# The first expert group of two mixture layers is routed and gathered in two pairs of experts instead of all four at once

**Trace summary.** The page is one execution under the profiler, slowest core; times in us unless marked ns, Lnnn a source line. Parts: engine busy times, 40 slices in busy tenths (PEclk is TensorE's granted clock), DMA queues, the critical chain, the costliest instruction groups (busy, mean ns, idle before and its releaser), DMA issues.

```text
span 1601.6 us, 29232 instructions
## 1 busy us (share of the span) xinstructions
PE 1424.7 (89%) x12036; PEld 1215.5 (76%) x12036; DVE 937.2 (59%) x1799; ACT 611.2 (38%) x1033; POOL 43.7 (3%) x45
## 2 busy tenths in 40 slices
PE   8998876689978665899999799999999998999998
PEld 6866433257654332699997479999999998899998
DVE  5665111158651111676667877666766668876666
ACT  5461110045611000444432364444444446754443
POOL 0000000001000000030000000000000000000000
PEclk9998988889989888999999999999999999999999
DMA  9946999996479999955463425455555453564510
GB/s 387 390 177 276 407 428 429 426 426 267 178 303 415 429 428 427 424 220 210 171 226 138 151 105 203 170 205 186 188 206 207 168 221 139 191 230 175 207 53 27
DMA packets 33071, 408.94 MB, mean 255 GB/s; under 512 B 3616, under 2 KB 5792, under 8 KB 8656
## 3 DMA queue, kind: packets, MB, share of 16 engines
q1 hardware_dynamic: 30528, 404.34, 63.6%
q10 hardware_dynamic: 2448, 3.24, 0.6%
HBM read 406.50 MB, written 1.06 MB: 254 GB/s over the span
## 4 chain that ended last, share of the span: by engine, by line
PE 71%; DMA 15%; DVE 7%; ACT 4%; issue 1%; POOL 0%; SPq 0%; POOLq 0%; DVEq 0%; ACTq 0%
PE bank L2155 15%; DMA ring<-stream 15%; PE bank L2077 10%; PE bank L2078 9%; PE bank L2081 9%; PE bank L690 3%; PE bank L1820 3%; PE bank L1852 2%; PE bank L1738 2%; PE bank L639 2%; PE bank L2288 2%; PE bank L696 2%; PE bank L668 1%; PE bank L1872 1%; PE bank L430 1%
## 5 line engine op out<-in xcount | busy, mean ns | idle before, releaser
L550 ACT ACTIVATE unit_hi<-ring 128x1024 fp32r<-128x1024 f32 x320 | 336.6, 1062 | 409.7 <-PE bank L2081 232.4
L555 DVE TENSOR_TENSOR unit_lo<-ring,unit_hi 128x1024 fp32r<-128x1024 f32 x320 | 391.3, 1231 | 151.2 <-ACT unit_hi L550 150.9
L2077 PE MATMUL bank<-near_both,unit_hi 128*128 128x256 f32 x1344 | 315.3, 277 | 0.0
L2078 PE MATMUL bank<-near_both,unit_hi 128*128 128x256 f32 x1344 | 314.4, 277 | 0.0
L2078 PEld LDWEIGHTS bank<-near_both,unit_hi 128*128 128x128 f32 x1344 | 252.7, 188 | 0.0
L2077 PEld LDWEIGHTS bank<-near_both,unit_hi 128*128 128x128 f32 x1344 | 252.5, 188 | 0.0
L1820 PE MATMUL bank<-ring,work 128*32 128x256 f32 x1792 | 128.5, 440 | 65.2 <-DMA ring<-stream 65.2
L2081 PE MATMUL bank<-near_both,unit_lo 128*128 128x256 f32 x1344 | 180.2, 276 | 0.2 <-DVE unit_lo L555 0.2
L2081 PEld LDWEIGHTS bank<-near_both,unit_lo 128*128 128x128 f32 x1344 | 165.0, 188 | 0.4 <-DVE unit_lo L555 0.4
L2155 PE MATMUL bank<-unit_hi,act_hi 128*128 128x256 f32 x672 | 161.8, 281 | 0.5 <-DVE act_lo L2230 0.5
L2155 PE MATMUL bank<-unit_hi,act_lo 128*128 128x256 f32 x672 | 162.0, 281 | 0.0
(11 more groups left out here) (353 smaller groups left out, 2005.6 us busy)
## 6 DMA issues: line engine op xcount, KB each, us to landing
ring<-stream SPq DMA_DIRECT2D x178, 2048.0 KB, 12.0
ring<-stream SPq DMA_DIRECT2D x12, 512.0 KB, 24.2
kept_slot<-ahead SPq DMA_DIRECT2D x2, 2048.0 KB, 26.9
ahead<-ahead SPq DMA_DIRECT2D x4, 1024.0 KB, 11.9
work<-ahead SPq DMA_DIRECT2D x2, 2048.0 KB, 8.8
ahead<-ahead SPq DMA_DIRECT2D x2, 2048.0 KB, 10.4
work<-ahead SPq DMA_DIRECT2D x2, 1280.0 KB, 5.8
work<-spread ACTq DMA_DIRECT2D x2, 1024.0 KB, 13.2
```

The lines of the kernel that those rows point to most:

```text
L550: nc.scalar.activation(high_buf(name, u), raw_unit(name, u), ACT.Copy).then_inc(hi_done, 1)
L555: low = nc.vector.tensor_tensor(low_buf(name, u), raw_unit(name, u), high_buf(name, u).bitcast(F32), ALU.subtract)
L2077: nc.tensor.matmul(out, high[:, k, :], near(near_hi, k), start=(k == 0), stop=False)
L2078: nc.tensor.matmul(out, high[:, k, :], near(near_lo, k), start=False, stop=False)
```

**Timings so far.**

| what | value |
| --- | --- |
| median of three executions | 1598.16 us (1597.0 to 1603.74) |
| the profiled execution's own time | 1603.7 us, span 1601.6 us |
| PE / PEld / DVE / ACT busy | 89% / 76% / 59% / 38% of the span |
| chain that ended last | PE 71%, DMA 15%, DVE 7%, ACT 4% |
| DMA over the span | 408.94 MB, mean 255 GB/s |
| DMA, 80 to 120, 120 to 160, 160 to 200, 200 to 240 us | 178, 276, 407, 428 GB/s |

**Computes.**

```python
for i in range(DEPTH):                      # DEPTH = 2
    x = x + mixer(rmsnorm(x, norm_mix[i]))
    x = x + ec_moe(rmsnorm(x, norm_ffn[i]), moe_w_router[i], moe_w_gate[i], moe_w_up[i], moe_w_down[i])
...
def ec_moe(h, w_router, w_gate, w_up, w_down):
    """each expert takes its top-C tokens by affinity"""
    cap = EC_FACTOR * s // N_EXPERTS        # 2 * 256 // 16 = 32 tokens for each expert
    aff = jax.nn.softmax(jnp.einsum('bsd,de->bse', h, w_router), axis=-1)
    gates, idx = lax.top_k(aff.transpose(0, 2, 1), cap)
    xs = jax.vmap(lambda hb, ib: hb[ib])(h, idx)
    g = jnp.einsum('becd,edf->becf', xs, w_gate)      # 1024 -> 512
    u = jnp.einsum('becd,edf->becf', xs, w_up)
    y = jnp.einsum('becf,efd->becd', jax.nn.silu(g) * u, w_down)
    y = y * gates[..., None]
    return ...                              # the rows of y added to the tokens they came from
```

**Change tried.** In both mixtures the first group is split into experts 0 and 1 and experts 2 and 3. VectorE ranks and selects the first pair and signals; then it does the same for the second pair. TensorE gathers 64 columns for the first pair, starts expert 0 on them, and gathers the 64 columns of the second pair within expert 0: one half (16 matmuls) before the transpose of the expert's activations, the other half after it. Each gather still has 32 matmuls, with the same 128x128 pieces of `x` as weights and 64 moving columns instead of 128. VectorE scales the first pair after two of its four rounds of the top-32 search, not after all four. The scaling of the second pair goes into expert 0 on ScalarE and VectorE. Later groups stay as they were, but for the counts they wait for.

```diff
+        def gather_pair_pe(pe, pair, half):
+            cols = slice(pair * PAIR_SLOTS, (pair + 1) * PAIR_SLOTS)      # PAIR_SLOTS = 64
+            for k in range(4 * half, 4 * half + 4):
+                for t in range(NT):
+                    mm = nc.tensor.matmul(pair_bank(pair, half)[:, (k % 4) * PAIR_SLOTS:(k % 4 + 1) * PAIR_SLOTS],
+                                          x[:, t, k * P:(k + 1) * P], pick_g[:, t, cols], start=(t == 0), stop=(t == NT - 1))
+            mm.then_inc(gathered, 1)
+
+        def pair_bank(pair, half):
+            return (bank[4 + half], bank[3 - 2 * half])[pair]
...
             pe.wait_ge(route_dve, d + 3)
-            gather_pe(pe, 0)
-            gather_pe(pe, 1)
+            gather_pair_pe(pe, 0, 0)
+            gather_pair_pe(pe, 0, 1)
...
                     for half, n in enumerate((na, nb)):
-                        if e == 0:
-                            pe.wait_ge(hcur_out[half], 4 * l + 1 + g)
+                        if first and e in (0, GRP // 2):
+                            pe.wait_ge(hcur_out[half], 5 * l + 1 + e // 2)
+                        elif e == 0:
+                            pe.wait_ge(hcur_out[half], 5 * l + 2 + g)
...
+                    if first and e == 0:
+                        pe.wait_ge(second_picked, l + 1)
+                        gather_pair_pe(pe, 1, 0)
                     pe.wait_ge(expert_act, 4 * seen + e + 1)
                     nc.tensor.transpose(bank[6][:, 0:P], act_e[:, e % 2, :], ident).then_inc(expert_turned, 1)
                     if ahead_gather:
                         gather_pe(pe, 1)
+                    if first and e == 0:
+                        gather_pair_pe(pe, 1, 1)
                     pe.wait_ge(expert_actT, 4 * seen + e + 1)
...
-            for e in range(GRP):
-                v.wait_ge(rank_turned, GRP * l + e + 1)
+            for pair, done in enumerate((route_dve, second_picked)):
+                for e in (2 * pair, 2 * pair + 1):
+                    v.wait_ge(rank_turned, GRP * l + e + 1)
+                    for t in range(NT):
+                        last = nc.vector.scalar_tensor_tensor(above[NT * e + t], bank[e][:, 0:T], aff[:, t, e:e + 1],
+                                                              band[:, P - t * P:P - t * P + T], ALU.subtract, ALU.is_gt,
+                                                              accum_out=rank[:, t, e:e + 1])
+                step(v, last)
+                step(v, picked_rows(rank, 2 * pair, 2 * pair + 2))
+                cols = slice(pair * PAIR_SLOTS, (pair + 1) * PAIR_SLOTS)
                 for t in range(NT):
...
-            step(v, last)
-            step(v, picked_rows(rank, 0, GRP))
-            for t in range(NT):
-                last = nc.vector.tensor_scalar(pick_g[:, t, :], pick[:, t, 0:P], stat[:, RS + t:RS + t + 1], None, ALU.mult)
-            last.then_inc(route_dve, 1)
+                    last = nc.vector.tensor_scalar(pick_g[:, t, cols], pick[:, t, cols], stat[:, RS + t:RS + t + 1], None,
+                                                   ALU.mult)
+                last.then_inc(done, 1)
...
-            for _ in range(CAP // 8):
+            for r in range(CAP // 8):
+                if r == 2:
+                    hcur_pair_dve(v, l, q, 0)
                 step(v, nc.vector.max(top8, src))
                 step(v, nc.vector.match_replace(dst, top8, src, -1.0))
                 src, dst = dst, src
-            hcur_dve(v, l, q)
```

More of the change, by code:

```diff
@@ L182, in build @@
         picked, staged = sem("picked"), sem("staged")
+        second_picked = sem("second_picked")
         rank_turned = sem("rank_turned")
@@ L1733, in build @@
         rank_bank = [[bank[5 + 2 * t - PROJ_AT[name][0] % 2] for t in range(NT)] for name in ("a_out", "c_out")]
+        PAIR_SLOTS = P // 2
+        def gather_pair_pe(pe, pair, half):
[7 more added lines that the diff above has]
+            return (bank[4 + half], bank[3 - 2 * half])[pair]
         def gather_pe(pe, half):
@@ L1861, in group @@
                     if first and e == 1:
+                        pe.wait_ge(hcur_out[1], 5 * l + 2)
                         others()
@@ L1880, in moe_pe, with hcur_pair_act, hcur_act @@
             group(E // GRP - 1, False, True)
-        def hcur_act(act, l, q, g=0):
-            act.wait_ge(gathered, 8 * l + 1 + 2 * g)
+        def hcur_pair_act(act, l, q, pair):
+            act.wait_ge(gathered, 10 * l + 1 + 2 * pair)
+            for k in range(4):
+                last = nc.scalar.activation(hcur[:, k, pair * PAIR_SLOTS:(pair + 1) * PAIR_SLOTS],
+                                            pair_bank(pair, 0)[:, k * PAIR_SLOTS:(k + 1) * PAIR_SLOTS], ACT.Copy,
+                                            scale=gains[:, q, k:k + 1])
+            last.then_inc(hcur_out[0], 1)
+        def hcur_act(act, l, q, g):
+            act.wait_ge(gathered, 10 * l + 3 + 2 * g)
             for k in range(4):
@@ L1896, in moe_act @@
             last.then_inc(route_act, 1)
-            hcur_act(act, l, q)
+            hcur_pair_act(act, l, q, 0)
             def others():
@@ L1911, in group @@
                         hcur_act(act, l, q, g + 1)
+                    if first and e == 0:
+                        hcur_pair_act(act, l, q, 1)
                     if e == 0:
@@ L1931, in moe_act, with hcur_pair_dve, hcur_dve @@
             group(E // GRP - 1, False, True)
-        def hcur_dve(v, l, q, g=0):
-            v.wait_ge(gathered, 8 * l + 2 + 2 * g)
+        def hcur_pair_dve(v, l, q, pair):
+            v.wait_ge(gathered, 10 * l + 2 + 2 * pair)
+            for k in range(4, KD):
+                last = nc.vector.tensor_scalar(hcur[:, k, pair * PAIR_SLOTS:(pair + 1) * PAIR_SLOTS],
+                                               pair_bank(pair, 1)[:, (k - 4) * PAIR_SLOTS:(k - 3) * PAIR_SLOTS],
+                                               gains[:, q, k:k + 1], None, ALU.mult)
+            last.then_inc(hcur_out[1], 1)
+        def hcur_dve(v, l, q, g):
+            v.wait_ge(gathered, 10 * l + 4 + 2 * g)
             for k in range(4, KD):
@@ L1959, in picked_rows @@
                 return last
-            for e in range(GRP):
-                v.wait_ge(rank_turned, GRP * l + e + 1)
-                for t in range(NT):
-                    last = nc.vector.scalar_tensor_tensor(above[NT * e + t], bank[e][:, 0:T], aff[:, t, e:e + 1],
-                                                          band[:, P - t * P:P - t * P + T], ALU.subtract, ALU.is_gt,
-                                                          accum_out=rank[:, t, e:e + 1])
-            step(v, last)
-            step(v, picked_rows(rank, 0, GRP))
-            for t in range(NT):
-                last = nc.vector.tensor_scalar(pick_g[:, t, :], pick[:, t, 0:P], stat[:, RS + t:RS + t + 1], None, ALU.mult)
-            last.then_inc(route_dve, 1)
+            for pair, done in enumerate((route_dve, second_picked)):
[8 more added lines that the diff above has]
+                cols = slice(pair * PAIR_SLOTS, (pair + 1) * PAIR_SLOTS)
+                for t in range(NT):
+                    last = nc.vector.tensor_scalar(pick_g[:, t, cols], pick[:, t, cols], stat[:, RS + t:RS + t + 1], None,
+                                                   ALU.mult)
+                last.then_inc(done, 1)
             v.wait_ge(route_pe, s + 2)
@@ L2014, in group @@
                         hcur_dve(v, l, q, g + 1)
+                    if first and e == 0:
+                        hcur_pair_dve(v, l, q, 1)
                     if e == 0:
@@ L2047, in moe_pool @@
             with pool.Fori(1, E // GRP) as g:
-                pool.wait_ge(gathered, 8 * l + 2 * g)
+                pool.wait_ge(gathered, 10 * l + 2 + 2 * g)
                 for t in range(NT):
```

**Forecast.** TensorE waits for VectorE in the first group; behind it the weight stream paces. Per mixture 1.9 us removed and 2.6 net added give +0.7, +1.4 for both; forecast 1599 us (+0.8 on 1598.16), range 1594.5 to 1602.5.

**After the run.** Run time stayed within half a per cent, up by 0.36%.

The change makes the kernel slower. Timed side by side, the changed kernel took 1607.08 us (median) and the kernel before 1601.13 us: a ratio of 1.0036 with a 95% interval of 1.0026 to 1.0047, or 5.8 us (4.2 to 7.5) of 1601. The forecast was 1599 us, +0.8 on the 1598.16 known then (its sum of terms said +1.4), with a range from 1594.5 to 1602.5. The profiled execution after has a span of 1607.0 us, before 1601.6.

A forecast was written before the change was run, and what follows sets the result against it.

The forecast's parts named there:

- the earlier start: Ahead of expert 0, each mixture: four of eight comparisons (1.7 us) and about 0.2 of the selection removed, 1.9 us.
- the second gather: Within expert 0: 32 added matmuls, at least 3.7 us, filling TensorE waits of 0.72 and 0.38 us, 2.6 us net.
- TensorE slow after its wait: First gather, following the wait for VectorE: 0.20 us a matmul, taken the same for 64 columns, so it hardly shrinks.
- strongest way to another side: First gather: 64 columns cut matmuls from 0.20 to about 0.12 us, stream keeps part of its lead; 1592 us.
- The stream: Weight queue, behind the first group: paces the stage, but has caught up at the group's end, 0.79 busy.
- head start: Weight stream starts 1.9 us earlier, as expert 0 releases its first slot earlier; not kept at the group's end.
- TensorE's time at the end of the group: End of the first group: the queue waits for TensorE's slots, so TensorE's small loss passes on in both mixtures.

**Why the prediction was wrong.**

**The main cause.** The kernel became 5.8 us slower where next to nothing was forecast, because the halved matmuls of the first gather held TensorE's granted clock at 0.50 until expert 0 had begun. Three terms make up the loss over both mixtures: the earlier start takes 3.6 us off, the second gather adds 4.8, and the clock adds 4.4. The first two were forecast; the third wasn't. In the kernel before, 32 gather matmuls of 128 columns raised the clock to 1.00 5.5 us after they began, before expert 0. In the changed kernel 32 gather matmuls of 64 columns, with no gap for 7.09 us, left it at 0.50, and it rose 2.9 us into expert 0, whose first 64 matmuls took 5.04 us and not 3.63. With each of the 64 columns sent twice, so that a matmul moves 128 again and nothing else changes, the kernel took 1601.13 us where the kernel before, timed beside it, took 1603.04: a ratio of 0.9992 (0.9977 to 1.0008). The gather and first products took 9.0 us in place of 12.1. The reverse shows it too: the kernel before with only its gather cut to 64 columns took 1609.46 us, 1.0047 of the original (1.0027 to 1.0068). That is more than the 3.6 us by which its start of the stage grew, and where the rest comes from stays open.

**The step that failed.** The prediction noted that the gather runs with "TensorE slow after its wait", 0.20 us each, and took the same for 64 columns. So it kept the clock as given: it asked what a slow clock does to the gather, and not what the gather does to the clock. The term it left out is 0.64 to 1.00 us in the gather and 1.3 to 1.4 in the products behind it: 2.1 and 2.3 us, 4.4 for both mixtures, where all terms of the forecast came to +1.4. That the time in absolute terms is 8 us over the 1599 forecast owes 3 us to something else: the kernel before, timed side by side, took 1601.13 us and not 1598.16. The prediction's strongest way to another side failed on the same ground. It let the narrow gather be faster while TensorE is slow, with 1592 us; in fact a matmul took 0.22 us at a clock of 0.50 with 64 columns (7.09 over 32), no less than with 128 in the kernel before (23 from 134.73 to 139.79 us), so there was nothing to win.

**The earlier start was right.** Four comparisons less and a halved selection were put at 1.9 us; the time from the first comparison to the gather fell from 4.43 to 2.61 us, 1.82, in both mixtures.

**The second gather was right.** It was put at 2.6 us net of the waits that it fills. The time from the end of expert 0's first products to its down product grew from 1.4 to 3.78 us, 2.4. With the second gather left out of the changed kernel the time was 1601.87 us, 1.0001 of the kernel before.

**The stream was right in part.** The prediction said that the weight stream starts 1.9 us earlier, that this head start isn't kept, and that TensorE's time at the end of the group goes on to the rest. There was no head start. Counted from the first comparison, the queue started to refill the first slot of expert 0 after 13.08 us in the changed kernel and after 12.80 us in the kernel before (12.98 and 12.44 in the second mixture), as the low clock made the products that release it longer. So the changed kernel can't show whether a head start would be kept. That TensorE's time goes on is borne out by the timed medians: the stage's start was 5.5 us longer over both mixtures and 5.8 us were timed, and with the gather wide and the second gather left out it was 4.7 us shorter and 4.3 us were timed (0.9973, 0.9957 to 0.9990).

In the six traces the clock read 0.50 at the start of all twelve first gathers, after a wait for VectorE of 0.94 to 2.76 us, and it went to 1.00 between 3.0 and 5.5 us into the gathers of 128 columns. With 64 columns 32 matmuls without a gap over 7.09 us didn't raise it, so the length of the work alone doesn't explain the rise here.

**What to carry to other kernels.**

Here the matmuls with which TensorE resumed after a wait set the clock of what came next, so cutting their columns cost 1.3 to 1.4 us behind them and saved nothing in them; look at the granted clock of the stretch after the one that is changed. Halving the columns of a matmul needn't halve its time: at a clock of 1.00 16 gather matmuls took 2.05 us with 128 columns and 1.93 us with 64, so splitting the product into two with half the columns each nearly doubled it. Overlap with short waits hid only the length of those waits (1.3 us of 3.7 here). If a narrow product must stand there, columns that nobody reads can pay: sending the 64 columns twice took 3.1 and 3.2 us off the two mixtures here.

**What the runs showed of the hardware that was not expected.**

- Full rows, busy engine, low clock. The PE column of the windows reads 1.00 busy in each microsecond from 139 to 142 us of the changed kernel, and the clock is 0.50 in all of them. So a busy share of 1.00 didn't tell whether the work raises the clock: 32 matmuls of 64 columns held 0.50 for 7.09 us in six gathers (three kernels, two mixtures each), and 128 columns of the same weights had raised it before they ended in all six of the others.
- At a clock of 0.50 a gather matmul took 0.22 us with 64 columns and with 128, and at 1.00 it took 0.12 with 64 (16 in 1.93 us).
- The clock also fell within full rows. In the kernel before, the router's second 16 matmuls of 16 columns run from 125.37 to 127.69 us, and the clock fell at 126.6 us with no wait ahead of it (busy PE, clock, DMA share, GB/s):

```profile
126.00:127.00 1.00, 1.00 (x10) 0.79 0.94 379
```

These 16 took 2.32 us and not the 1.86 us of the changed kernel, where the clock fell 1.6 us after their end. So most of the 0.6 us by which the changed kernel was ahead at its first comparison is where the clock fell, and not the change. It fell so in the first mixture of three of the six kernels; no run tells why in these.

- The rise came sooner in the wide gathers of pairs (3.0 to 3.9 us after their start, in four gathers) than in the kernel before (5.5 and 4.8 us). The wait for VectorE ahead of them was also shorter, 0.94 us and not 2.76. No run here tells whether that or the position in time is the reason.
